# Recurrence stage of a two-block network: each group of products spread over all four quarters of the matmul array, in jobs of four chunks

## The chip, the cores and the metric

One NeuronCore of a Trainium2 chip runs the whole program. TensorE (PE) multiplies, VectorE (DVE) and ScalarE (ACT) empty its results from PSUM and do the elementwise work, GpSimd (POOL) masks, SyncE (SP) issues most DMAs. The metric is the time on the device. Before the change it was 2411.75 us, the median of three runs (2410.09 to 2411.97).

## The reference

Two transformer-like blocks on 512 tokens of width 1024, all in float32. The part that matters here is the RWKV-7 mixer of the first block: 16 heads, each with a 64x64 state that is updated for every token.

```python
def step(state, inp):
    r_t, w_t, k_t, v_t, aa_t, bb_t = inp
    sa = jnp.einsum('bhvk,bhk->bhv', state, aa_t)
    state = state * w_t[:, :, None, :] + sa[..., None] * bb_t[:, :, None, :] + v_t[..., None] * k_t[:, :, None, :]
    return state, jnp.einsum('bhvk,bhk->bhv', state, r_t)

state0 = jnp.zeros((b, RWKV_HEADS, RWKV_HEAD_DIM, RWKV_HEAD_DIM), f32)
_, y = lax.scan(step, state0, (tm(r_h), tm(w_h), tm(k_h), tm(v_h), tm(-kk), tm(kk * a_h)))
```

Around it stand attention, projections, gates, a convolutional feed-forward, and a second block with latent attention and a mixture of experts. None of these is touched.

## The kernel before

The kernel does not scan token by token. It cuts the 512 tokens into eight chunks of 64 and turns the recurrence into 64x64 matrix products for each chunk and head. The heads are taken in four rounds, which the code calls `q`. A round has four heads: two pairs, `s` = 0 and 1, and in each pair two heads, `e` = 0 and 1, one in partitions 0 to 63 and one in 64 to 127.

A round begins with projections (line 661, six of them with eight 128x512 matmuls each) and elementwise preparation. Then come the products, by name:

- transposes of the operands by a product with a 64x64 identity: `tv`, `tat`, `tbh`, `tkh`;
- the chunk matrices `ab`, `abT`, `akT`, `rbT`, `rkT`, which DVE masks as it empties them (lines 2052 and 2113 to 2120);
- the inverse of a triangular 64x64 matrix, built in five levels (2, 4, 8, 16, 32). A level makes `y` from a block mask of the matrix (masked by POOL, line 1912) and the inverse so far, then adds one product to the inverse (`x`) and one to its transpose (`xT`);
- `w1`, `sav`, `z`, `r`, `y0`, `g`, `h`, which turn the inverse into what the chunks hand on. `y0` and `h` add two products into one result.

In the code a job is one name and one pair `s`: `per_chunk` (line 766) issues eight chunks times two heads, 16 matmuls of 64x64 by 64x64, all into one PSUM bank of 512 columns. Head `e` = 0 reads partitions 0 to 63 and writes partitions 0 to 63; head `e` = 1 does the same in the upper half. So a job uses two of the four 64x64 quarters of the array, the two on its diagonal. Each matmul of float32 stands in the trace as two weight loads and two matmuls: two passes.

Four PSUM banks serve these jobs, 4 and 5 for `s` = 0 and 6 and 7 for `s` = 1, used in turn by the place of the name in the list `PRODUCTS`. A job therefore waits until the job of the same pair two names earlier has been emptied; four jobs can be under way. The list also says who empties a name: "A" is ACT, a copy (line 1456), and "D" is DVE, a mask or an addition (lines 2052, 2056). PE, ACT and DVE each take the jobs in the order in which the code lists them. PE signals `made` after each job, ACT and DVE signal `emptA` and `emptD`, and PE waits for these counts before it reuses a bank or reads a result.

After the last job of a round PE goes on to the next round's projections at once. The DMAs of the stage that follows the four rounds are issued when all jobs are emptied.

Of the kernel before, what the change touches and what calls it, by code (L numbers as in the profile page):

```python
# [95 lines left out]
for _name, _k in PHASES:  # L96
# [13 lines left out]
PRODUCTS = [("lora", "A"), ("ssq", "A"), ("bonus", "D"), ("tv", "A"), ("tat", "A"), ("tbh", "A"), ("tkh", "A"),  # L110
            ("ab", "D"), ("abT", "D"), ("akT", "D"), ("rbT", "D"), ("rkT", "D")]
for _b in LEVELS:
    PRODUCTS += [(f"y{_b}", "A")] + ([(f"x{_b}", "D")] if _b != LEVELS[-1] else []) + [(f"xT{_b}", "D")]
PRODUCTS += [("w1", "A"), ("sav", "A"), ("z", "A"), ("r", "D"), ("y0", "A"), ("g", "D"), ("h", "A")]
PNAMES = [n for n, _ in PRODUCTS]
PER_QUAD = {e: 2 * sum(e in who for _, who in PRODUCTS) for e in "AD"}


def product_bank(name, sub):

    return 4 + 2 * sub + PNAMES.index(name) % 2


def emptied(quad, product, sub, engine):

    i = PNAMES.index(product)
    n = 2 * sum(engine in who for _, who in PRODUCTS[:i])
    if engine in PRODUCTS[i][1]:
        n += sub + 1
    else:  # L130
        n += 0
    return quad * PER_QUAD[engine] + n
# [17 lines left out]
def build(nc, a, stop=99):  # L150

    with ExitStack() as ctx:
# [48 lines left out]
        tmp = [[area(20480 + (s * 14 + i) * T, T) for i in range(14)] for s in range(2)]  # L201
        LOW = area(34816, T)
# [215 lines left out]

        pairs = [(qt, hp) for qt in (3, 2, 1, 0) for hp in range(4)]
# [52 lines left out]
        def _(sp):  # L472
# [52 lines left out]
            sp.wait_ge(made, 8 * len(PRODUCTS))  # L525
# [121 lines left out]
        def _(pe):  # L647
# [90 lines left out]
            made_n = [0]  # L738

            def product(q, name, s, body, dep=()):  # L740
                i = made_n[0]
                made_n[0] += 1
                assert PNAMES[(i // 2) % len(PRODUCTS)] == name and i % 2 == s

                idx = (i // 2) % len(PRODUCTS)
                held = [(q, PNAMES[idx - 2])] if idx >= 2 else [(q, PNAMES[0])] if idx else [(q - 1, PNAMES[-1]), (q - 1, PNAMES[-2])]
                for pq, pn in held:
                    for e, sm in (("A", emptA), ("D", emptD)):
                        if pq >= 0 and e in PRODUCTS[PNAMES.index(pn)][1]:
                            pe.wait_ge(sm, emptied(pq, pn, s, e))  # L750
                for d in dep:
                    for e, sm in (("A", emptA), ("D", emptD)):
                        if e in PRODUCTS[PNAMES.index(d)][1]:
                            pe.wait_ge(sm, emptied(q, d, s, e))
                b = product_bank(name, s)
                last = body(b, 9 + 4 * s - b)
                last.then_inc(made, 1)
# [12 lines left out]
            for q in range(4):  # L770
# [14 lines left out]
                for s in range(2):  # L785
                    j = 2 * q + s

                    def lora(A, B, j=j):
                        pe.matmul(ps[:, A, :], W2A2[0:64, j * P:j * P + P], LOW[0:64, :], start=True, stop=True)
                        return pe.matmul(ps[:, B, :], W2A2[64:128, j * P:j * P + P], LOW[64:128, :], start=True, stop=True)  # L790
                    product(q, "lora", s, lora)
                m = slot()
                projected(m, 0, 2)
                for s in range(2):
                    pe.wait_ge(chan, 6 * q + 1 + s)
                    product(q, "ssq", s, lambda A, B: pe.matmul(ps[:, A, :], headones, tmp[s][10], start=True, stop=True))
# [4 lines left out]
                for s in range(2):  # L801
                    pe.wait_ge(chan, 6 * q + 3 + s)
                    product(q, "bonus", s, lambda A, B: pe.matmul(ps[:, A, :], headones, tmp[s][10], start=True, stop=True))
                pe.wait_ge(freed["D"], BEFORE["rkv"]["D"] + 6 * q + 6)
                for s in range(2):
                    t_ = tmp[s]
                    product(q, "tv", s, lambda A, B: per_chunk(A, [(t_[2], eye64)]))
                for name, b in (("tat", 6), ("tbh", 5), ("tkh", 3)):
                    for s in range(2):
                        t_ = tmp[s]  # L810
                        pe.wait_ge(chan, 6 * q + 5 + s)
                        product(q, name, s, lambda A, B: per_chunk(A, [(t_[b], eye64)]))
                for name, l, x in (("ab", 6, 4), ("abT", 4, 6), ("akT", 8, 6), ("rbT", 4, 0), ("rkT", 8, 0)):
                    for s in range(2):
                        t_ = tmp[s]
                        product(q, name, s, lambda A, B: per_chunk(A, [(t_[l], t_[x])]))
                nlev = len(LEVELS)
                for li, b in enumerate(LEVELS):
                    prev = ("ab", "abT") if li == 0 else (f"x{LEVELS[li - 1]}", f"xT{LEVELS[li - 1]}")
                    mb = 6 if li % 2 == 0 else 8  # L820
                    for s in range(2):
                        t_ = tmp[s]
                        pe.wait_ge(maskp, q * 2 * nlev + 2 * li + s + 1)
                        product(q, f"y{b}", s, lambda A, B: per_chunk(A, [(t_[mb], t_[2])]), dep=prev)
                    if b != LEVELS[-1]:
                        for s in range(2):
                            t_ = tmp[s]
                            product(q, f"x{b}", s, lambda A, B: per_chunk(A, [(t_[3], t_[4])]), dep=(f"y{b}",))
                    for s in range(2):
                        t_ = tmp[s]  # L830
                        product(q, f"xT{b}", s, lambda A, B: per_chunk(A, [(t_[4], t_[3])]), dep=(f"y{b}",))
                fin = f"xT{LEVELS[-1]}"
                for s in range(2):
                    t_ = tmp[s]
                    product(q, "w1", s, lambda A, B: per_chunk(A, [(t_[11], t_[1])]), dep=(fin,))
                for s in range(2):
                    t_ = tmp[s]
                    product(q, "sav", s, lambda A, B: per_chunk(A, [(t_[3], t_[4])]), dep=("w1",))
                for s in range(2):
                    t_ = tmp[s]  # L840
                    product(q, "z", s, lambda A, B: per_chunk(A, [(t_[3], t_[7])]), dep=())
                for s in range(2):
                    t_ = tmp[s]
                    product(q, "r", s, lambda A, B: per_chunk(A, [(t_[5], t_[12])]), dep=("z",))
                for s in range(2):
                    t_ = tmp[s]
                    product(q, "y0", s, lambda A, B: per_chunk(A, [(t_[2], t_[12]), (t_[1], t_[13])]), dep=("sav",))
                for s in range(2):
                    t_ = tmp[s]
                    product(q, "g", s, lambda A, B: per_chunk(A, [(t_[5], t_[9])]))  # L850
                for s in range(2):
                    t_ = tmp[s]
                    product(q, "h", s, lambda A, B: per_chunk(A, [(t_[9], t_[2]), (t_[10], t_[1])]))
# [548 lines left out]
        def _(act):  # L1402
# [45 lines left out]
            np_ = len(PRODUCTS)  # L1448

            def made_wait(q, name, s):  # L1450
                act.wait_ge(made, 2 * np_ * q + 2 * PNAMES.index(name) + s + 1)

            def empty_copied(q, name, s, dst):

                made_wait(q, name, s)
                act.activation(dst, ps[:, product_bank(name, s), :], ACT.Copy).then_inc(emptA, 1)  # L1456

            for q in range(4):
                if q:
                    act.wait_ge(made, 2 * np_ * q)  # L1460
                    act.wait_ge(emptD, PER_QUAD["D"] * q)
                for s in range(2):
                    j = 2 * q + s
                    made_wait(q, "lora", s)
                    act.activation(tmp[s][3], ps[:, 4 + 2 * s, :], ACT.Sigmoid, bias=col("w0", j)).then_inc(act_link, 1)
# [20 lines left out]
                for s in range(2):  # L1486
                    made_wait(q, "ssq", s)
                    act.activation(tmp[s][10], ps[:, product_bank("ssq", s), :], ACT.Sqrt, bias=ZERO).then_inc(emptA, 1)
# [1208 lines left out]
```

## Time and profile before

| what | value |
| --- | --- |
| median of the three runs | 2411.75 us |
| the profiled execution: span from first to last instruction | 2412.6 us |
| PE busy | 2214.5 us, 92% |
| DVE busy | 1143.3 us, 47% |
| ACT busy | 737.0 us, 31% |
| POOL busy | 217.7 us, 9% |
| share of line 766 (the 64x64 products) in the costliest PE groups | 227.7 + 36.2 us |

The page has no other time for the profiled execution than its span, which is 0.85 us above the median of the runs. Busy time of PE counts each matmul to its modelled end, so a busy PE can hold fewer matmuls than it could. The view of stretches gives a table of busy times and the clock granted to TensorE; 1.00 is the higher of its two levels (2.4 GHz) and 0.50 the lower (1.2 GHz). The chain of waits is the chain of work that ended last, followed back.

### The profile page before, as it was taken

How to read it: one execution, taken by the hardware profiler on the slowest of the kernel's cores; microseconds unless marked ns; L12 is line 12 of the kernel's file. 1: busy time of each engine (PE TensorE's matmuls, PEld its weight loads, DVE VectorE, ACT ScalarE, POOL GpSimd, SP SyncE). 2: the span in 40 equal slices, each digit the busy share in tenths (PEclk: the TensorE clock that was granted, in tenths of full speed). 3: DMA queues.
4: the chain of work that ended last, by engine and by line, in shares of the span. 5: the costliest groups of instructions: out<-in, count | busy, mean ns of one | idle time of the engine just before them, and what ended most of it. 6: DMA issues, size and time to landing. Idle time of an engine off the chain costs nothing.

```text
span 2412.6 us, 41218 instructions
## 1 busy us (share of the span) xinstructions
PE 2214.5 (92%) x17720; PEld 1576.1 (65%) x17720; DVE 1143.3 (47%) x2011; ACT 737.0 (31%) x1107; POOL 217.7 (9%) x97
## 2 busy tenths in 40 slices
PE   7999898989989999988989999979899999699994
PEld 5485858585436889765668888857645677456563
DVE  4545454543657565344567774243355643511113
ACT  2323222221441222254343332252234532422222
POOL 0020202020000000000123434410000000000001
PEclk9999999999989999999999999989999999899997
DMA  8201010102446566200423332245120133479994
GB/s 254 88 4 48 8 40 17 39 18 85 146 140 227 163 204 187 64 1 18 140 70 92 100 87 96 96 76 143 31 83 18 44 101 105 181 290 405 404 417 167
DMA packets 216315, 295.27 MB, mean 122 GB/s; under 512 B 7640, under 2 KB 191872, under 8 KB 207968
## 3 DMA queue, kind: packets, MB, share of 16 engines
q1 hardware_dynamic: 210784, 274.85, 33.8%
q0 software_dynamic: 3072, 9.74, 1.9%
q10 hardware_dynamic: 2304, 8.39, 0.9%
q8 instruction: 125, 2.05, 0.4%
q14 instruction: 30, 0.25, 0.0%
HBM read 279.84 MB, written 13.11 MB: 121 GB/s over the span
## 4 chain that ended last, share of the span: by engine, by line
PE 79%; DVE 8%; ACT 5%; DMA 4%; issue 2%; SPq 1%; POOL 0%; POOLq 0%; ACTq 0%; DVEq 0%
PE ps L661 11%; PE ps L1148 10%; PE ps L766 10%; PE ps L989 8%; PE ps L957 6%; PE ps L1179 5%; PE ps L1359 4%; PE ps L1206 3%; PE ps L1013 3%; DMA ring<-in_w_up 3%; PE ps L1043 2%; PE ps L1059 2%; PE ps L1332 2%; PE ps L1130 2%; PE ps L1380 2%
## 5 line engine op out<-in xcount | busy, mean ns | idle before, releaser
L766 PE MATMUL ps<-arena 64*64 64x64 f32 x7168 | 227.7, 222 | 15.4 <-POOL arena L1912 8.8
L766 PEld LDWEIGHTS ps<-arena 64*64 64x64 f32 x7168 | 222.5, 138 | 20.2 <-POOL arena L1912 9.6
L661 PE MATMUL ps<-hT,ring 128*128 128x512 f32 (+1 forms) x480 | 212.7, 599 | 3.1 <-ACT hT L1430 2.4
L1918 POOL TENSOR_TENSOR w_low<-ring,w_high 128x2048 fp32r<-128x2048 f32 x22 | 102.0, 4634 | 828.3 <-ACT w_high L1672 828.3
L661 PEld LDWEIGHTS ps<-hT,ring 128*128 128x128 f32 (+1 forms) x480 | 89.9, 189 | 120.3 <-issue 117.6
L1148 PE MATMUL ps<-h_high,w_low 128*128 128x512 f32 x352 | 140.1, 398 | 7.1 <-DVE h_low L2333 7.0
L1148 PE MATMUL ps<-h_low,w_high 128*128 128x512 f32 x352 | 140.6, 399 | 0.0
L1148 PE MATMUL ps<-h_high,w_high 128*128 128x512 f32 x352 | 140.0, 398 | 0.0
L1456 ACT ACTIVATE arena<-ps 128x512 f32<-128x512 f32 x104 | 62.1, 597 | 211.5 <-PE ps L766 201.3
L2239 DVE CUSTOM_DVE_ANT_0 arena<-ps,arena 128x256 f32<-128x256 f32 (+3 forms) x160 | 67.0, 468 | 124.8 <-PE ps L1059 124.7
L2056 DVE TENSOR_TENSOR arena<-ps,arena 128x512 f32<-128x512 f32 x88 | 60.9, 692 | 119.4 <-PE ps L766 119.2
L1359 PE MATMUL ps<-ring,arena 128*64 128x256 f32 x960 | 110.4, 380 | 2.8 <-DMA ring<-in_w_up 2.0
L2355 DVE TENSOR_TENSOR rstd<-arena 128x512 f32<-128x512 f32 x22 | 98.8, 4492 | 16.7 <-ACT arena L1714 16.7
L989 PE MATMUL ps<-h_high,w_low 128*128 128x512 f32 x256 | 102.8, 402 | 3.2 <-issue 3.2
L661 PE MATMUL ps<-arena,ring 128*128 128x512 f32 (+1 forms) x208 | 95.3, 613 | 10.8 <-DVE arena L2444 6.4
L1614 ACT ACTIVATE arena<-arena,small 128x384 f32<-128x384 f32 (+6 forms) x96 | 68.0, 708 | 111.7 <-DVE small L2247 111.7
L989 PE MATMUL ps<-h_low,w_high 128*128 128x512 f32 x256 | 102.0, 399 | 0.0
L989 PE MATMUL ps<-h_high,w_high 128*128 128x512 f32 x256 | 101.6, 397 | 0.0
L1359 PEld LDWEIGHTS ps<-ring,arena 128*64 128x64 f32 x960 | 72.8, 137 | 43.7 <-issue 7.7
L1912 POOL TENSOR_TENSOR arena<-arena,const 128x512 f32<-128x512 f32 x40 | 49.6, 1270 | 474.5 <-DVE arena L2052 450.4
L1991 DVE SCALAR_TENSOR_TENSOR arena<-arena,small 128x256 f32<-128x256 f32 x168 | 81.4, 485 | 14.4 <-DMA arena<-in_w_ada 8.9
L1148 PEld LDWEIGHTS ps<-h_high,w_low 128*128 128x128 f32 x352 | 66.5, 189 | 26.7 <-issue 7.3
(410 smaller groups left out, 4397.3 us busy)
## 6 DMA issues: line engine op xcount, KB each, us to landing
ring<-in_w_in SPq DMA_DIRECT2D x54, 1024.0 KB, 5.3
arena<-in_w_ada SPq DMA_DIRECT2D x80, 512.0 KB, 4.0
arena<-in_w_down SPq DMA_DIRECT2D x32, 1024.0 KB, 9.2
ring<-in_w_gate SPq DMA_DIRECT2D x30, 1024.0 KB, 9.5
ring<-in_w_up SPq DMA_DIRECT2D x30, 1024.0 KB, 11.0
ring<-in_w_up SPq DMA_DIRECT2D x44, 512.0 KB, 5.0
ring<-in_w_down SPq DMA_DIRECT2D x8, 1024.0 KB, 5.0
y_scratch<-arena ACTq DMA_DIRECT2D x16, 512.0 KB, 7.8
```

Source lines behind the costliest of these rows:

```text
L661: mm = pe.matmul(dst, w[:, k, hf * P:hf * P + width], rhs(k), start=(start and k == 0), stop=(stop and k == kts - 1))
L766: mm = pe.matmul(ps[r, bank, cc], l[r, cc], x[r, 0:64] if x is eye64 else x[r, cc], start=(i == 0), stop=(i == len(terms) - 1))
L957: mm = pe.matmul(ps[:, bank, :], w_[:, k, hf * P:hf * P + P], x_, start=(k == 0 and i_ == 0), stop=(k == n_ - 1 and i_ == 2))
L989: mm = pe.matmul(ps[:, bank, :], w_[:, k, hf * P:hf * P + P], x_[:, k, :], start=(k == 0 and i_ == 0), stop=(k == KT - 1 and i_ == 2))
L1013: mm = pe.matmul(ps[:, hh % 4, tt * 256:tt * 256 + 256], x_[:, k, tok:tok + P], w_[:, k, :], start=(k == 0 and i_ == 0), stop=(k == KT - 1 ...
L1148: mm = pe.matmul(ps[:, (2 * (m - first) + g) % 4, :], w_[:, k, :], x_[:, k, :], start=(k == 0 and i_ == 0), stop=(k == KT - 1 and i_ == 2))
L1179: mm = pe.matmul(ps[:, hh % 4, :], w_[:, k, hf * P:hf * P + P], x_, start=(kt == 0 and i_ == 0), stop=(kt == FT - 1 and i_ == 2))
L1206: mm = pe.matmul(ps[:, o % 4, :], w_[:, k, hf * P:hf * P + P], x_[:, k, :], start=(k == 0 and i_ == 0), stop=(k == KT - 1 and i_ == 2))
L1359: mm = pe.matmul(ps[e * SLOTS:(e + 1) * SLOTS, 2 + part, 0:256], XE[:, j, k, e * SLOTS:(e + 1) * SLOTS], w[:, k, :], start=(k == 0), stop= ...
L1918: pool.tensor_tensor(W_LOW[:, slot_, :], ring[:, slot_, :], W_HIGH[:, j % 2, :].bitcast(F32), ALU.subtract).then_inc(w_low, 1)
L1991: ins = stt(ACC[:, j % 5, :], w[:, k, :], c[k], ACC[:, j % 5, :], ALU.mult, ALU.add)
L2355: tt(val, sil[:, jj % 2, :], cvt[jj % 2][1], ALU.mult).then_inc(dve_link, 1)
```

## The change

A job is now one name and one half `g` of the chunks: four chunks, but of all four heads. For a chunk the code issues the two heads of pair 0 and then the two heads of pair 1. The results of pair 0 go to the partition half that they were read from. The results of pair 1 cross: head 0 reads partitions 0 to 63 and writes 64 to 127, head 1 reads 64 to 127 and writes 0 to 63. So the four heads of a chunk stand in the four different quarters. Pair 0 writes one bank and pair 1 the next, 256 columns each, and a job holds two banks. A job waits until the job two before it is emptied, whatever its name; two jobs can be under way.

Since crossing swaps the halves of pair 1, each product has to read operands that stand in the same half. Two names, `tat` and `xT32`, are made without crossing (`crossed=False`), so that the second pair returns to its own halves; they use two quarters. The transposed inverse is no longer updated by a product of its own with the old transpose. It is now a transpose (`T1`, `T2`, `T4`, `T8`, `T16`, a product with the identity) of the inverse, which takes the place of `xT2` to `xT16`. A round has 31 names and 62 jobs where it had 30 names and 60 jobs.

```diff
+FRONT = [("tv", "A"), ("ab", "D"), ("tbh", "A"), ("abT", "D"), ("tat", "A"), ("akT", "D"), ("tkh", "A"), ("rbT", "D"),
+         ("T1", "A"), ("rkT", "D")]
+for _i, _b in enumerate(LEVELS):
+    CHAIN += [(f"y{_b}", "A")] + ([(f"T{LEVELS[_i - 1]}", "D")] if _i else [])
+    CHAIN += [(f"x{_b}", "D")] if _b != LEVELS[-1] else [("w1", "A"), (f"xT{_b}", "D")]
+BACK = [("sav", "A"), ("z", "D"), ("y0", "A"), ("r", "D"), ("h", "A"), ("g", "D")]
+def job_bank(name, part):
+    return 4 + 2 * (JOB_AT[name, part] % 2)
...
-                held = [(q, PNAMES[idx - 2])] if idx >= 2 else [(q, PNAMES[0])] if idx else [(q - 1, PNAMES[-1]), (q - 1, PNAMES[-2])]
...
-            def per_chunk(bank, terms):
-                for c in range(NCH):
...
-                        for e in range(2):
-                            r = slice(e * 64, e * 64 + 64)
-                            mm = pe.matmul(ps[r, bank, cc], l[r, cc], x[r, 0:64] if x is eye64 else x[r, cc],
-                                           start=(i == 0), stop=(i == len(terms) - 1))
+            def job(q, name, part, body):
+                i = JOB_AT[name, part]
+                if q or i >= 2:
+                    e, n_ = job_emptied(q if i >= 2 else q - 1, (i - 2) % NJOBS)
+                    pe.wait_ge(emptied_by[e], n_)
+                body(job_bank(name, part)).then_inc(made, 1)
+            def tiles(bank, g, terms, crossed=True):
+                for c in range(4 * g, 4 * g + 4):
+                    cc = slice(c * C, c * C + C)
+                    for i, (l, x) in enumerate(terms):
+                        for s in range(2):
+                            for e in range(2):
+                                r = slice(e * 64, e * 64 + 64)
+                                o = slice(64 - e * 64, 128 - e * 64) if s and crossed else r
+                                mm = pe.matmul(ps[o, bank + s, c % 4 * C:c % 4 * C + C], tmp[s][l][r, cc],
+                                               eye64[r] if x is eye64 else tmp[s][x][r, cc],
+                                               start=(i == 0), stop=(i == len(terms) - 1))
...
+                product(q, "tv", [(2, eye64)])
+                pe.wait_ge(chan, 6 * q + 6)
+                product(q, "ab", [(6, 4)])
+                product(q, "tat", [(6, eye64)], crossed=False)
...
+                    if li:
+                        product(q, before, [(2, eye64)], after=(f"x{LEVELS[li - 1]}",))
+                    if b != LEVELS[-1]:
+                        product(q, f"x{b}", [(3, 4)], after=(f"y{b}", before))
+                    else:
+                        product(q, "w1", [(11, 1)], after=("tv", "akT"))
+                        product(q, f"xT{b}", [(4, 3)], after=(f"y{b}", before), crossed=False)
...
-            def empty_copied(q, name, s, dst):
-                made_wait(q, name, s)
-                act.activation(dst, ps[:, product_bank(name, s), :], ACT.Copy).then_inc(emptA, 1)
+            def empty_copied(q, name, dst):
+                for g in range(2):
+                    made_wait(q, name, g)
+                    act.activation(dst(g), pair_bank(name, g), ACT.Copy).then_inc(emptA, 1)
...
-                            lk.done(tt(chunks(t_[3]), chunks(t_[5]), rep(cst("pair1T"), NCH), ALU.mult))
-                            tt(chunks(t_[3]), chunks(t_[3]), rep(eye64, NCH), ALU.add).then_inc(emptD, 1)
+                for name, d, mask in (("abT", 5, "upper"), ("akT", 11, "upper"), ("rbT", 12, "upto"), ("rkT", 13, "upto")):
+                    empty_masked(q, name, d, mask)
```

On PE, the products of one round before. A row with `const` in its source is a transpose, a product with the identity; L803 are the two matmuls of the bonus term.

```order
L803 MATMUL ps<-arena,const 128x512 x2
L766 MATMUL ps<-const,arena 64x64 x128
L766 MATMUL ps<-arena 64x64 x896
```

The same place of the changed kernel.

```order
L824 MATMUL ps<-arena,const 128x512 x2
L779 MATMUL ps<-const,arena 64x64 x32
L779 MATMUL ps<-arena 64x64 x32
L779 MATMUL ps<-const,arena 64x64 x32
L779 MATMUL ps<-arena 64x64 x32
```

The pattern of these last four rows goes on: `tv`, `ab`, `tbh`, `abT` and so forth, a transpose (emptied by ACT) and a chunk matrix (emptied by DVE) in turn, two jobs of 16 matmuls each. Before, the four transposes came first, 128 matmuls in a row, and all the rest behind them.

On DVE, from the masking of `abT` to the adding of the levels, before:

```order
L2118 TENSOR_TENSOR arena<-ps,const 128x512 [waits made]
L2119 TENSOR_TENSOR arena<-arena,const 128x512 [waits dve_link]
L2120 TENSOR_TENSOR arena<-arena,const 128x512 [waits dve_link]
L2052 TENSOR_TENSOR arena<-ps,const 128x512 [waits made] x6
L2056 TENSOR_TENSOR arena<-ps,arena 128x512 [waits made] x20
```

The same stretch of the changed kernel; `made` is PE's signal after a job.

```order
L2122 TENSOR_TENSOR arena<-arena,const 128x2x256 [waits dve_link]
L2058 TENSOR_TENSOR arena<-ps,const 128x2x256 [waits made] x8
L2063 TENSOR_TENSOR arena<-ps,arena 128x2x256 [waits made] x2
L2068 COPY arena<-ps 128x2x256 [waits made] x2
L2063 TENSOR_TENSOR arena<-ps,arena 128x2x256 [waits made] x2
L2068 COPY arena<-ps 128x2x256 [waits made] x2
```

The three operations for each pair of `abT` are one operation for each half. In the levels an added row of `xT` has become a copy (`T`). Every operation still handles 512 elements in each partition, now 256 from each of two banks.

## Rows read from the trace of the kernel before

**Rows 1.** The page, busy us, share of the span, instructions.
```profile
PE 2214.5 (92%) x17720; PEld 1576.1 (65%) x17720; DVE 1143.3 (47%) x2011; ACT 737.0 (31%) x1107; POOL 217.7 (9%) x97
```
**Rows 2.** The page, costliest groups: busy, mean ns, idle before.
```profile
L766 PE MATMUL ps<-arena 64*64 64x64 f32 x7168 | 227.7, 222 | 15.4 <-POOL arena L1912 8.8
...
L1456 ACT ACTIVATE arena<-ps 128x512 f32<-128x512 f32 x104 | 62.1, 597 | 211.5 <-PE ps L766 201.3
...
L2056 DVE TENSOR_TENSOR arena<-ps,arena 128x512 f32<-128x512 f32 x88 | 60.9, 692 | 119.4 <-PE ps L766 119.2
L1359 PE MATMUL ps<-ring,arena 128*64 128x256 f32 x960 | 110.4, 380 | 2.8 <-DMA ring<-in_w_up 2.0
```
**Rows 3.** Stretches, four rounds from the DVE wait on: length, then busy, PEclk.
```profile
122.29:190.17 67.88, 63.65 (x1985) 62.47 (x1985) 27.19 (x41) 14.93 (x25) 12.41 (x10) 0.95 0.02 4
...
487.14:554.62 67.48, 64.11 (x1985) 62.92 (x1985) 27.20 (x41) 14.93 (x25) 12.38 (x10) 0.95 0.02 4
sum 270.16, PE 254.73 PEld 249.65 DVE 108.78 ACT 59.70 POOL 49.56; mean PE 63.68 PEld 62.41 DVE 27.19 ACT 14.93 POOL 12.39
```
**Rows 4.** Timeline of PE, first round: start, length, count, idle before.
```profile
117.16 2.08 PE L766 MATMUL ps<-const,arena 64*64 64x64 f32 x64
122.29 7.36 PE L766 MATMUL ps<-const,arena 64*64 64x64 f32 x192 [3.05 <-DVE arena L2106]
...
142.75 12.57 PE L766 MATMUL ps<-arena 64*64 64x64 f32 x363 [2.21 <-POOL arena L1912]
155.73 11.74 PE L766 MATMUL ps<-arena 64*64 64x64 f32 x376 [0.41 <-issue]
```
**Rows 5.** Timeline of DVE, front of the first round.
```profile
121.46 1.28 DVE L2106 TENSOR_TENSOR arena<-ps,arena 128x512 f32<-128x512 f32 x2
```
**Rows 6.** Timeline of ACT, copies near the end of the second round.
```profile
299.46 0.60 ACT L1456 ACTIVATE arena<-ps 128x512 f32<-128x512 f32 x1 [0.34 <-PE ps L766]
300.39 0.60 ACT L1456 ACTIVATE arena<-ps 128x512 f32<-128x512 f32 x1 [0.34 <-PE ps L766]
```
**Rows 7.** Chain of waits, 128 to 148 us: start, length, what.
```profile
127.98 2.62 PE ps L766 x89
130.60 0.02 issue
130.62 0.70 DVE arena L2113
...
136.78 0.70 DVE arena L2120
137.49 0.04 issue
137.53 3.04 PE ps L766 x96
```
**Rows 8.** Timeline of PE: two matmuls in the two row halves.
```profile
204.10 0.69 PE L789 MATMUL ps<-arena 64*128 64x512 f32 x1
204.10 0.69 PE L790 MATMUL ps<-arena 64*128 64x512 f32 x1
204.63 0.59 PE L789 MATMUL ps<-arena 64*128 64x512 f32 x1
204.64 0.59 PE L790 MATMUL ps<-arena 64*128 64x512 f32 x1
```
**Rows 9.** Groups by form: a full-width matmul of 256 columns.
```profile
L1232 PE MATMUL ps<-ring,arena 128*128 128x256 f32 x16 | 3.7, 386 | 0.0
```
**Rows 10.** Stretches: length, busy PE, PEld, DVE, ACT, POOL, then PEclk.
```profile
122.60:126.02 3.42, 3.42 (x72) 3.42 (x69) 0.14 (x1) 0.85 (x2) 0.00 (x0) 0.50 0.00 0
...
1081.00:1135.00 54.00, 43.14 (x481) 33.87 (x478) 29.42 (x164) 28.63 (x68) 0.00 (x0) 1.00 0.01 2
```
**Rows 11.** Stretches: a half-busy PE and what follows it.
```profile
582.00:586.80 4.80, 2.23 (x6) 0.68 (x4) 3.21 (x7) 0.00 (x0) 0.00 (x0) 1.00 0.48 153
586.80:597.00 10.20, 9.04 (x10) 2.85 (x10) 4.82 (x11) 0.00 (x0) 0.00 (x0) 0.50 0.62 197
```

More of the change, by code:

```diff
@@ L107, with job_made, job_emptied @@
 GATE_BANKS, OUT_BANKS = (1, 3), (0, 2, 4, 5)
[L110 to L132, printed above, removed]
+JOBS = [("lora", 0, "A"), ("lora", 1, "A"), ("ssq", 0, "A"), ("ssq", 1, "A"), ("bonus", 0, "D"), ("bonus", 1, "D")]
+FRONT = [("tv", "A"), ("ab", "D"), ("tbh", "A"), ("abT", "D"), ("tat", "A"), ("akT", "D"), ("tkh", "A"), ("rbT", "D"),
+         ("T1", "A"), ("rkT", "D")]
+CHAIN = []
+for _i, _b in enumerate(LEVELS):
+    CHAIN += [(f"y{_b}", "A")] + ([(f"T{LEVELS[_i - 1]}", "D")] if _i else [])
+    CHAIN += [(f"x{_b}", "D")] if _b != LEVELS[-1] else [("w1", "A"), (f"xT{_b}", "D")]
+BACK = [("sav", "A"), ("z", "D"), ("y0", "A"), ("r", "D"), ("h", "A"), ("g", "D")]
+JOBS += [(n, g, e) for n, e in FRONT + CHAIN + BACK for g in range(2)]
+NJOBS = len(JOBS)
+JOB_AT = {(n, g): i for i, (n, g, _) in enumerate(JOBS)}
+PER_QUAD = {e: sum(who == e for _, _, who in JOBS) for e in "AD"}
+def job_made(quad, name, part):
+    return quad * NJOBS + JOB_AT[name, part] + 1
+def job_bank(name, part):
+    return 4 + 2 * (JOB_AT[name, part] % 2)
+def job_emptied(quad, i):
+    engine = JOBS[i][2]
+    return engine, quad * PER_QUAD[engine] + sum(who == engine for _, _, who in JOBS[:i + 1])
 class Link:
@@ L770, in _, with product @@
+                return mm
+            def product(q, name, terms, after=(), crossed=True):
+                for g in range(2):
+                    for d in after:
+                        await_emptied(q, d, g)
+                    job(q, name, g, lambda bank: tiles(bank, g, terms, crossed))
             for q in range(4):
@@ L795, in _ @@
                     pe.wait_ge(chan, 6 * q + 1 + s)
-                    product(q, "ssq", s, lambda A, B: pe.matmul(ps[:, A, :], headones, tmp[s][10], start=True, stop=True))
+                    job(q, "ssq", s, lambda bank: pe.matmul(ps[:, bank, :], headones, tmp[s][10], start=True, stop=True))
                 projected(m, 1, 3)
@@ L802, in _ @@
                     pe.wait_ge(chan, 6 * q + 3 + s)
-                    product(q, "bonus", s, lambda A, B: pe.matmul(ps[:, A, :], headones, tmp[s][10], start=True, stop=True))
+                    job(q, "bonus", s, lambda bank: pe.matmul(ps[:, bank, :], headones, tmp[s][10], start=True, stop=True))
                 pe.wait_ge(freed["D"], BEFORE["rkv"]["D"] + 6 * q + 6)
-                for s in range(2):
-                    t_ = tmp[s]
-                    product(q, "tv", s, lambda A, B: per_chunk(A, [(t_[2], eye64)]))
@@ L808, in _ @@
[L808 to L816, printed above, removed]
@@ L832, in _ @@
[L832 to L841, printed above, removed]
@@ L842, in _ @@
[L842 to L850, printed above, removed]
```

209 lines of the change are left out of this document (102 added, 107 removed).

## The prediction

> **What bounds the kernel now.** I read the page first. PE is busy for 92% of the span [rows 1], and the 64x64 products of line 766 are its costliest group; ACT and DVE stood idle in front of the copies and additions that empty them for 201.3 and 119.2 us, and both times the releaser is PE [rows 2]. So in this stage PE is late and the emptying engines are early. The table of stretches says how much there is to win: from the moment at which DVE lets PE go on to the last product, the four rounds take 270.16 us in all, 67.5 us each, of which PE is busy 63.7, DVE 27.2, ACT 14.9 and POOL 12.4 us [rows 3]. The timeline shows the same as long rows of line 766 with gaps of 0.4 to 3.05 us between them [rows 4].
>
> Next, what a job costs. The first two jobs (`tv`) are 64 passes in 2.08 us [rows 4], and a matmul's modelled end lies some 0.2 us behind the last start. That leaves 1.87 us for 64 passes: 29 ns a pass, 0.93 us a job of 32. ACT's copies confirm it: they start 0.93 us apart, 0.60 us of copy and 0.34 us of waiting for PE [rows 6]. Each pass streams 64 columns and loads its own weights. Two quarters work, so one quarter takes a pass every 58 ns.
>
> **Do four quarters work side by side?** No row shows four. The pairs that it is made of do show. Two matmuls in different row halves, which write the same partitions in two banks, start at the same 204.10 us and both take their second pass 0.53 us later [rows 8]; run in turn they would start one behind the other. Two matmuls in different column halves, each streaming its own data through all rows (line 1359), need 110.4 us for 960 passes of 256 columns, 115 ns each [rows 2]; the full-width form with as many columns needs 3.7 us for 16, 231 ns each [rows 9]. So column halves overlap fully too, and the second case asks as much of each partition's reads as four quarters do, the first as much of its writes. I take four at once: a quarter still takes 58 ns for a pass, a job of 32 passes takes 8 x 58 ns = 0.47 us. The bounds are 0.47 and today's 0.93; nothing in the rows makes a job in four quarters shorter than a quarter's own eight passes.
>
> **The sum.** With jobs this short PE no longer sets the pace, because only two jobs can be under way: a job waits for the job two before it to be emptied, which is the same half of the previous name. So a name costs the whole loop, and both halves run in its shadow:
> - from the emptying to PE's first weight load 0.04 us where one wait stands in the way [rows 7], up to 0.41 us by the longest such `issue` gap [rows 4]; I take 0.10, near the former, since most jobs carry one to three waits of which the last one counts;
> - filling 0.47 us;
> - from the last start to the copy 0.2 us of tail and 0.02 [rows 7];
> - emptying 0.60 us on ACT, 0.69 on DVE [rows 2]. The copies now read two banks, 512 elements as before. The new DVE copy (`T`, `z`) has no row; between 0.60, as on ACT, and 0.70 like every DVE operation of this size [rows 7], I take 0.69.
>
> That is 1.39 us for a name that ACT empties and 1.48 for one of DVE. 14 names of ACT give 19.5 us, 17 of DVE 25.2 us, together 44.6. On top come 0.7 for the second operation of `ab` [rows 7], 0.9 for the double terms of `y0` and `h`, 0.9 because `tat` and `xT32` stay in two quarters, together 47.1 us. At the end the second half of the last name adds some 0.8 us and the last emptying, which PE need not await, takes 0.9 away.
>
> What lies beside: DVE has 34 jobs of 0.69 us and little more, some 27 us, ACT 28 of 0.60, some 17, POOL the same ten masks, 12.4 us in all, issued a level ahead; POOL's first mask now follows `akT` and not `rkT`, so the 2.21 us gap [rows 4] goes. The gaps of the three-operation `abT` [rows 7] go as well. In exchange `tv`, which PE did while it waited for DVE [rows 4], now waits for the bonus term to be emptied [rows 5] and lies behind that point; it is in the sum as a name. The projections and preparation between rounds stay as they are.
>
> The clock: PE now starts a round after 3.05 us of idling, and then runs at 0.50 for 3.4 us [rows 4, 10]. That stays, and the thin front of the round may prolong it. Where PE was busy 43.14 of 54 us, 80%, it kept 1.00 [rows 10]; after a stretch in which it was busy 2.23 of 4.80 us, it fell to 0.50 [rows 11]. In the new stage PE shows about 2 x (0.47 + 0.2) of 1.45 us, about 90%, so I expect the higher level through the levels and charge 1.5 us a round for the front (one to two windows like the one in rows 10, in which a job takes double).
>
> A round then takes 47 + 1.5 = some 49 us in place of 67.5. Four rounds save 4 x 18.5 = 74 us: 2412.6 - 74 = 2338.6 in the profile, and 0.85 less as the median of the runs, 2338. By itself this case spans 2322 to 2350: 45.5 us a round (0.04 for the release, no price for the clock) to 52.
>
> **Rivals.**
>
> Issue-bound passes. Four quarters want 128 passes with their weight loads in the 1.87 us in which PE now issues 64; today's sustained best is 29 ns a pass. Single starts stand 0.00 to 0.01 us apart [rows 8], which speaks for a faster supply, but no long run shows it. If the supply stops at three quarters of today's interval or a little above, 22 to 25 ns, a job takes 0.70 to 0.80 us, each of 31 names 0.23 to 0.33 us more, a round 56 to 60 with the clock: 2366 to 2382.
>
> The Trainium skill ("TensorE: Matmul & The Clock Gate", Back-to-back issue gap) gives about 25 ns as an issue floor for matmuls of 1 to 64 columns. By that rule it would be the upper end of this rival, near 2382; the 29 ns average of the trace lies above the floor and so agrees with it, and only the close single starts speak against it.
>
> Two by two. The second pair starts when the first has finished, for instance because both quarters that write one partition half exclude each other. A job stays 0.93 us. Then the loop is 0.1 + 0.93 + 0.22 + 0.65 = 1.90 for two jobs, hardly over PE's own 1.87; 31 names make 59, the extras 3.5 and the clock 1.5: 64, and four rounds save 14 us: 2397. Rows 8 speak against it.
>
> The lower clock (the slower side). Short jobs with a wait behind each could drop PE to 0.50 for the whole stage, as behind the half-busy stretch [rows 11]. A job then takes 0.93 instead of 0.47 and its tail 0.1 more: 0.56 a name, 17 us, 1.9 us for the uncrossed and double jobs, a round 47 + 19 = 66; and the projections behind it run at half speed for one or two windows of 3.4 us, 1.7 to 3.4 us a round. That is 68 to 70 us, up to 10 us slower in all: 2420. It decides if the low level covers the stage and reaches into the projections; if it covers half of the stage, 2338 + 4 x 9 = 2374. For it speaks that the loads on each quarter are thin, against it the 80% stretch in rows 10.
>
> **Chances.** Four quarters and a high clock 0.67; issue-bound 0.12; two by two 0.09; the clock low for about half of the stage 0.06; low throughout, slower, 0.06. The range 2320 to 2383 takes in the first case but for its edges, the second, and the half-low clock, about 0.8. Faster by over 0.2% (4.8 us, about what a measurement of this kernel can tell from no change) 0.89, within 0.2% 0.04, slower 0.07: the last from the low clock throughout and a share of surprises.
>
> **What would show it.** Step by step, in the changed kernel's profile: the 64x64 products come at about 15 ns a pass inside a job and a job's 32 passes span 0.5 us (29 ns: two by two; 22 to 25: issue). PE's idle time in front of these products grows from some 15 us to over 60, released in turn by ACT copies and DVE additions; PE takes over ACT's and DVE's role as the one that waits. Copies of one engine for neighbouring names stand some 2.9 us apart, two names. The four stretches from the bonus term to the last product are 49 us each and the stretches between them unchanged at 54 us (487.14 - 122.29 us less the first three rounds, 270.16 - 67.48, is 162.2 for three [rows 3]). PEclk in the stage stays above 0.9. The new DVE copy takes 0.6 to 0.7 us. The forecast is wrong if a round takes over 52 us, or if something outside the rounds moves by more than a few us.

## The result, and the profile after

The changed kernel takes 2403.8 us (median of 20 runs, 2394.59 to 2416.82), the kernel before 2411.86 us in its runs beside them (20 runs, 2401.16 to 2415.89). The ratio is 0.9973, 95% interval 0.9963 to 0.9982: 0.3% faster. The forecast was 2338.0 with a range of 2320 to 2383. The sign is right, nine tenths of the gain did not come, and the time lies outside the range.

The page of the changed kernel: first the row that answers to [rows 1], then the groups that answer to those of line 766 [rows 2], in which line 779 now issues all products, and the queue that carries instructions.

```profile
PE 2134.4 (89%) x17976; PEld 1487.9 (62%) x17976; DVE 1136.5 (47%) x2003; ACT 736.4 (31%) x1107; POOL 217.8 (9%) x97
...
L779 PE MATMUL ps<-arena 64*64 64x64 f32 x6144 | 142.1, 236 | 49.3 <-issue 27.9
...
L779 PE MATMUL ps<-const,arena 64*64 64x64 f32 x2304 | 60.3, 245 | 35.5 <-DVE arena L2118 20.2
...
q8 instruction: 126, 2.06, 0.4%
```

PE is busy for 80 us less, 60 of them in the four rounds (254.73 us before, 194.93 now), as four quarters at once should bring. But in front of the products of line 779 it now stands idle for 49.3 + 35.5 us, and the largest releaser of the first group is neither ACT nor DVE but `issue`: time in which the engine waited for nothing that the profile shows. The four rounds, cut as in [rows 3] (length, busy PE, PEld, DVE, ACT, POOL, then PEclk):

```profile
121.85:184.59 62.74, 45.92 (x2112) 40.82 (x2113) 25.19 (x38) 16.72 (x28) 12.50 (x10) 0.97 0.02 4
238.68:305.74 67.06, 49.01 (x2112) 43.63 (x2112) 25.47 (x38) 16.63 (x28) 12.55 (x10) 0.90 0.02 4
359.84:424.47 64.63, 50.43 (x2112) 45.04 (x2113) 24.87 (x38) 16.40 (x28) 12.50 (x10) 0.86 0.02 4
478.56:543.58 65.02, 49.58 (x2113) 44.58 (x2113) 24.90 (x38) 16.28 (x28) 12.46 (x10) 0.88 0.02 4
sum 259.45, PE 194.93 PEld 174.07 DVE 100.43 ACT 66.02 POOL 50.01; mean PE 48.73 PEld 43.52 DVE 25.11 ACT 16.51 POOL 12.50
```

A round takes 64.9 us on average where it took 67.5 and where I expected 49. The four together give 10.7 us less than before. The stretches between them are as they were, 54.1 us (184.59 to 238.68): `tv` has moved behind the wait for the bonus term, but that wait ends no later. The rest of the program scatters by some us from one execution to the next: in this profiled execution, the shortest of the 20, it was 9.1 us less than before (2392.8 - 259.45 against 2412.6 - 270.16), in another one, shown below, 4.0 us more (2404.2 - 257.74). The gain to be explained is thus the 11 to 12 us of the rounds, of which the medians show 8.1.

What PE waits for in this part of the program (us in total, times, longest):

```profile
PE ps L779 <- issue: 31.9, 45, 1.8
PE ps L779 <- DVE arena L2118: 20.2, 4, 5.1
PE ps L779 <- ACT arena L1462: 10.2, 37, 0.3
PE ps L779 <- DVE arena L2063: 7.7, 19, 1.3
PE ps L779 <- DVE arena L2068: 5.1, 13, 0.4
```

Before, the same view had 1.6 us of `issue` in four waits. The timeline of PE in the first round shows where they lie (start, length, count, idle before):

```profile
133.53 0.69 PE L779 MATMUL ps<-const,arena 64*64 64x64 f32 x32
134.44 0.56 PE L779 MATMUL ps<-const,arena 64*64 64x64 f32 x21 [0.22 <-DVE arena L2058]
135.42 0.39 PE L779 MATMUL ps<-const,arena 64*64 64x64 f32 x10 [0.41 <-issue]
...
138.16 0.56 PE L779 MATMUL ps<-const,arena 64*64 64x64 f32 x20 [0.25 <-DVE arena L2058]
139.11 0.39 PE L779 MATMUL ps<-const,arena 64*64 64x64 f32 x11 [0.39 <-issue]
...
180.03 2.19 PE L779 MATMUL ps<-arena 64*64 64x64 f32 x127 [1.23 <-issue]
183.84 0.82 PE L779 MATMUL ps<-arena 64*64 64x64 f32 x34 [1.61 <-issue]
```

The first row is a job as forecast: 32 passes in 0.69 us, of which some 0.2 are the tail. The next job breaks off after 21 passes, in the middle, where no semaphore stands. It goes on at 135.42. The next break ends at 139.11, then come 142.52, 146.50, 150.49, 154.07 and so on; in the last two rows, where PE runs almost without a wait, 127 passes lie from one break to the next. A pass is two instructions, a weight load and a matmul, and each of PE's waits for a semaphore, a few in a block, is one more. Counted so, the gaps on `issue` in the trace lie 256 instructions apart, or a multiple of 256, to within two. There are 14 of these blocks from 131.69 to 183.84, 3.73 us each, at a granted clock of 1.00.

### The profile page after: what moved, and what is told of

It reads as the page before. It is cut to its first block, busy times and chain, and to the rows that moved or that the text cites. A ratio compares the mean times of both kernels' runs of the same rounds, so it can differ in the third digit from the quotient of the medians.

```text
span 2392.8 us, 41700 instructions
## 1 busy us (share of the span) xinstructions
PE 2134.4 (89%) x17976; PEld 1487.9 (62%) x17976; DVE 1136.5 (47%) x2003; ACT 736.4 (31%) x1107; POOL 217.8 (9%) x97
## 4 chain that ended last, share of the span: by engine, by line
PE 76%; DVE 9%; ACT 6%; issue 4%; DMA 4%; SPq 1%; POOL 0%; POOLq 0%; ACTq 0%; DVEq 0%
PE ps L678 12%; PE ps L1150 10%; PE ps L991 8%; PE ps L779 6%; PE ps L959 6%; PE ps L1181 5%; PE ps L1361 4%; PE ps L1208 3%; PE ps L1015 3%; PE ps L1045 2%; DMA ring<-in_w_up 2%; PE ps L1334 2%; PE ps L1061 2%; PE ps L1132 2%; PE ps L1382 2%
## 5 line engine op out<-in xcount | busy, mean ns | idle before, releaser
L779 PE MATMUL ps<-arena 64*64 64x64 f32 x6144 | 142.1, 236 | 49.3 <-issue 27.9
L779 PEld LDWEIGHTS ps<-arena 64*64 64x64 f32 x6144 | 125.3, 147 | 64.2 <-issue 53.6
L779 PE MATMUL ps<-const,arena 64*64 64x64 f32 x2304 | 60.3, 245 | 35.5 <-DVE arena L2118 20.2
L1710 ACT ACTIVATE arena<-ps,cols 128x512 f32<-128x512 f32 x44 | 34.2, 778 | 159.1 <-PE ps L1150 159.1
```

Source lines behind the costliest of these rows:

```text
L779: mm = pe.matmul(ps[o, bank + s, c % 4 * C:c % 4 * C + C], tmp[s][l][r, cc], eye64[r] if x is eye64 else tmp[s][x][r, cc], start=(i == 0), ...
```

## The experiments

The theory after this reading: PE's instructions arrive in blocks of 256, and a block can't be had in less than some 3.5 to 3.7 us. Its rivals are that four quarters don't really work side by side, and that the loop of fill, tail and emptying costs more than I had worked out.

**The supply by itself.** Ahead of `tv`, each round issues 1024 more matmuls that wait for nothing, in a different form in each round: (columns, in four quarters or in two).

```diff
+                if name == "tv" and part == 0:
+                    run(job_bank(name, part), *RUNS[q])
+            RUNS = [(64, True), (64, False), (128, True), (16, True)]
+            def run(bank, n_, crossed):
+                for i in range(256):
+                    ...
+                            pe.matmul(ps[o, bank + (s if crossed else 0), 0:n_], tmp[s][2][r, cc], tmp[s][2][r, 0:n_], start=True, stop=True)
```

> The changed kernel with 1024 extra 64x64-weight matmuls, without any wait among them, in front of the first transpose of each round; their results are overwritten. Round 1: 64 columns, four quarters. Round 2: 64 columns, two quarters. Round 3: 128 columns, four quarters. Round 4: 16 columns, four quarters. Each set is 2048 passes, 4096 instructions (weight load and matmul). Supply theory: TensorE's instructions arrive in blocks of 256, and a block cannot take less than some 3 to 3.6 us, whatever its matmuls cost. Then the sets of 64 and of 16 columns in four quarters take the same time, 47 to 58 us, with a pause inside at every 256 instructions; the set in two quarters takes 60 us as in the kernel before. Loop theory (the pace is set by releasing, filling and emptying banks, and TensorE itself is free): 64 columns in four quarters take 30 us, 16 columns less than that, 15 to 20 us, and no pauses.

It took 2639.51 us, beside 2407.69 for the kernel before on the same chip. The four added runs of 2048 passes, alone (length, busy PE, busy PEld, PEclk), in the order of the list:

```profile
122.21:178.82 56.61, 36.12 (x2047) 34.15 (x2048) 0.94 0.02 5
295.10:357.71 62.61, 62.48 (x2047) 62.26 (x2048) 0.96 0.02 4
477.02:536.98 59.96, 59.25 (x2047) 57.92 (x2048) 0.97 0.02 4
656.07:714.71 58.64, 56.54 (x2047) 55.54 (x2048) 0.50 0.02 4
```

And in PE's timeline the first of them, then rows of the third (128 columns) and of the fourth (16 columns, at the lower clock):

```profile
129.91 2.09 PE L782 MATMUL ps<-arena 64*64 64x64 f32 x128 [1.19 <-issue]
133.38 2.10 PE L782 MATMUL ps<-arena 64*64 64x64 f32 x128 [1.37 <-issue]
136.84 2.09 PE L782 MATMUL ps<-arena 64*64 64x64 f32 x128 [1.37 <-issue]
140.30 2.10 PE L782 MATMUL ps<-arena 64*64 64x64 f32 x128 [1.37 <-issue]
144.04 2.10 PE L782 MATMUL ps<-arena 64*64 64x64 f32 x128 [1.64 <-issue]
...
509.49 27.66 PE L782 MATMUL ps<-arena 64*64 64x128 f32 x994 [0.31 <-issue]
...
679.72 21.83 PE L782 MATMUL ps<-arena 64*64 64x16 f32 x768 [0.42 <-issue]
701.96 7.37 PE L782 MATMUL ps<-arena 64*64 64x16 f32 x256 [0.41 <-issue]
```

Nothing is waited for here, and in the first run PE still stops, after 310 passes and from then on after exactly 128, every time. Inside a block the passes run at (2.09 - 0.2) / 127 = 15 ns each, 60 ns for one quarter: the quarters do work side by side, and the first rival falls. From block to block it takes 3.46 to 3.74 us in these rows, and 4.01 once further on. So this form, which would need some 30 us by the array, took 56.61.

The other forms say less than I had hoped, since the array alone holds them most of the time. A pass of 128 columns in four quarters takes 28 ns (27.66 us for 994), and one of 16 columns at the lower clock no less (7.37 - 0.2 us for 256); by themselves 2048 of either would fill up to 57 us. They took 59.96 and 58.64, with short stops of 0.3 to 0.4 us, and these too lie a multiple of 128 passes apart. Whether 16 columns at the higher clock would also take 57 us, as the supply theory has it, no run shows, since that run was at 0.50 from end to end.

The form in two quarters, with 62.61, is held by the array, and it lies just 11% above the first. That is the trap: a pass in two quarters takes 29 to 31 ns, and the supply gives one each 3.46 / 128 to 3.74 / 128 = 27 to 29 ns. The kernel before stood close to both limits at once.

The Trainium skill ("Runtime: NRT & Kernel Launch", Instruction fetch mechanics) says that an engine's instructions are refilled in blocks of 16 KiB, 256 of them, through a DMA queue of their own, and that crossing a block boundary is mostly hidden. The block size agrees with this trace. The hiding does not: in the first run a crossing leaves PE idle for 1.2 to 1.6 us in the rows shown, since 256 instructions are used up in some 2 us.

The queue's own view fits. From 132 to 184 us of the changed kernel, 14 packets for 14 blocks, 16 KB each:

```profile
DMA packets 14, 0.23 MB, mean 4 GB/s; under 512 B 0, under 2 KB 0, under 8 KB 0
...
q8 instruction: 14, 0.23, 1.8%
```

At 4 GB/s and 1.8% this is no matter of bandwidth. A packet is in transit for some 1.1 us of a block's 3.73 (an estimate: 1.8% of 16 engines' 52 us, over 14 packets). The packet records of the unwaited run say the same: the ten from 124.10 on take 0.9 to 1.4 us each and start 3.3 to 4.1 us apart, so no two overlap. Around one of them, PE resumes at 133.38, the packet runs from 134.53 to 135.48, and PE resumes again at 136.84. So one block is fetched at a time, and the limit is a latency of which the transfer is some 30%; what the rest is made of, no run here takes apart.

**Half the instructions, the same array time.** Each matmul of the stage takes two chunks' columns with the first chunk's weights, so there are half as many. The loads of the second chunk are left out, and its products with them.

```diff
-                for c in range(4 * g, 4 * g + 4):
+                for c in range(4 * g, 4 * g + 4, 2):
+                    two = slice(c * C, c * C + 2 * C)
...
-                                mm = pe.matmul(ps[o, bank + s, c % 4 * C:c % 4 * C + C], tmp[s][l][r, cc],
-                                               eye64[r] if x is eye64 else tmp[s][x][r, cc],
+                                mm = pe.matmul(ps[o, bank + s, c % 4 * C:c % 4 * C + 2 * C], tmp[s][l][r, cc],
+                                               EYE2[r] if x is eye64 else tmp[s][x][r, two],
```

> The changed kernel with each two chunks' matmuls made one of 128 columns with the first chunk's weights (the second chunk's result is therefore not the right one): the array streams the same columns, the instructions of the 64x64 products are half as many, jobs, copies and waits are the same. Supply theory: the pauses go, a round falls from 63 to 67 us to the loop's own 47 to 50, the span by some 60 us to about 2335. Loop theory: nothing of the loop has changed, a round stays within 2 us of what it was, the span within 10 us. If the clock were the reason, a round would stay as well.

It took 2349.38 us, beside 2407.69 for the kernel before on the same chip. The first two rounds and the sum of four:

```profile
123.20:174.10 50.90, 43.70 (x1056) 33.05 (x1056) 25.65 (x38) 16.73 (x28) 12.40 (x10) 0.96 0.01 3
228.23:279.80 51.57, 45.34 (x1056) 34.02 (x1056) 25.85 (x38) 16.73 (x28) 12.41 (x10) 0.92 0.01 3
...
sum 204.95, PE 178.32 PEld 135.31 DVE 102.90 ACT 66.91 POOL 49.63; mean PE 44.58 PEld 33.83 DVE 25.72 ACT 16.73 POOL 12.41
```

And what PE waits for:

```profile
PE ps L782 <- DVE arena L2121: 20.3, 4, 5.1
PE ps L782 <- ACT arena L1465: 9.0, 38, 0.4
PE ps L782 <- DVE arena L2066: 4.6, 19, 0.3
```

With the same jobs, the same emptying and the same columns, the waits on `issue` are gone and a round takes 51.2 us. That is the loop that the forecast worked out, 2 us longer than its 49. So the second rival, a mis-sized loop, has 9 us (204.95 against 4 x 49), and the instruction count has nearly all of 259.45 - 204.95 = 54.5 us. Not quite all, as a pass of 128 columns takes the array a little less than two of 64: a job spans 0.67 us with its tail in place of 0.69, which over 31 names and four rounds is some 2.5 us.

**The kernel before with half the instructions.** The same edit in the kernel before, to see whether it too was held by the supply. Again the second chunk of each two isn't computed.

```diff
-                for c in range(NCH):
+                for c in range(0, NCH, 2):
...
-                            mm = pe.matmul(ps[r, bank, cc], l[r, cc], x[r, 0:64] if x is eye64 else x[r, cc],
+                            mm = pe.matmul(ps[r, bank, two], l[r, cc], EYE2[r] if x is eye64 else x[r, two],
```

> The kernel before with each two chunks' matmuls made one of 128 columns with the first chunk's weights (the second chunk's result is therefore not the right one). It halves the instructions of the 64x64 products; two quarters still stream every column. Supply theory: before the change a block took 3.73 us of array time, a little more than its supply needs, so halving the instructions brings only the shorter pass time, 109 ns for 128 columns against 2 x 58 ns: 3 to 5 us a round, 15 to 20 us in all, where the same edit took 55 us off the changed kernel. If the supply had bound the kernel before as well, it would fall as far as that.

2391.11 us, beside 2406.59: 15.5 us less. Its rounds are 250.08 us in place of 270.16, with 992 passes of 128 columns in 60 us of busy PE, 59 to 60 ns each, 30 ns for 64 columns; before, 1985 passes took 63.65, 32 ns each [rows 3]. Most of these 20 us are the array's own. Within undisturbed jobs the starts in the two traces lie 54.6 ns apart for 128 columns and 29.2 ns for 64, so a round has 992 x (58.4 - 54.6) ns = 3.8 us less to stream, 15 us in four. What is left for the supply in that kernel is 5 us in four rounds at most, some 1 us a round. Where the edit took 55 us from the changed kernel's rounds, it took 20 here.

**Two quarters, everything else as changed.** The second pair doesn't cross.

```diff
-                                o = slice(64 - e * 64, 128 - e * 64) if s and crossed else r
+                                o = slice(64 - e * 64, 128 - e * 64) if False else r
```

> The changed kernel without crossing: both pairs write the half that they read, so each job uses two quarters and takes 0.93 us (the operands of pair 1 stand in the wrong halves for some products). Supply theory: a block of 256 instructions takes 3.73 us in two quarters and hardly less in four, so crossing buys little: a round takes 64 to 70 us, 0 to 5 us more than with crossing. Loop theory, where four quarters save half of each filling: a round takes 14 to 16 us more than with crossing, near 80.

Nothing is left out by this edit after all: if no name crosses, every operand stays in the half in which its product reads it, and the expectation's remark on wrong halves doesn't hold. 2416.43 us, beside 2407.69. The first round and the sum:

```profile
121.51:189.43 67.92, 67.10 (x2112) 66.10 (x2112) 25.87 (x38) 16.72 (x28) 12.44 (x10) 0.98 0.01 4
...
sum 273.78, PE 269.32 PEld 264.10 DVE 102.92 ACT 66.87 POOL 49.79; mean PE 67.33 PEld 66.02 DVE 25.73 ACT 16.72 POOL 12.45
```

So the new order of jobs with its added name costs 3.6 us (273.78 against 270.16), and crossing gives back 14.3 (to 259.45). PE is busy throughout at 32 ns a pass, and `issue` shows 0.9 us in all: what the array does in its own time hides the supply.

**Half of the emptying.** In rounds two to four, ACT's copies and DVE's operations handle 256 of a job's 512 elements (but for `ab`, `y0`, `h`, `r` and `g`); the rest of each result is left out. The first round is the control.

```diff
+                w_ = 256 if q == 0 or name == "y0" else 128
...
-                    act.activation(dst(g), pair_bank(name, g), ACT.Copy).then_inc(emptA, 1)
+                    act.activation(dst(g)[:, :, 0:w_], pair_bank(name, g)[:, :, 0:w_], ACT.Copy).then_inc(emptA, 1)
```

> The changed kernel in which, from the second round on, ACT and DVE empty only half of the columns of a job (the rest keeps old values), except for y0, h, r and g: a copy or addition takes 0.3 to 0.4 us in place of 0.6 to 0.7. The first round is whole and serves as the control. Loop theory: each of some 26 names becomes 0.3 us shorter, a round loses 8 us. Supply theory: TensorE then waits longer for its next block instead; only the part of a block before its packet is asked for gets shorter, a round loses 1 to 4 us and the idle time that TensorE spends on nothing the profile shows grows.

2397.54 us. The control, one of the others, and PE's waits:

```profile
123.17:188.52 65.35, 47.87 (x2112) 42.78 (x2112) 25.43 (x38) 16.72 (x28) 12.49 (x10) 0.92 0.02 4
242.63:305.68 63.05, 45.36 (x2112) 40.72 (x2113) 18.30 (x38) 11.59 (x28) 12.52 (x10) 0.95 0.02 4
...
PE ps L779 <- issue: 45.8, 50, 1.9
...
PE ps L779 <- ACT arena L1463: 3.8, 13, 0.3
```

DVE's work in a round fell by 7.1 us and ACT's by 5.1, the round by 2.3 to 2.8. PE's waits for ACT fell from 10.2 to 3.8 us, and those on `issue` rose from 31.9 to 45.8. The waits for ACT and for lines 2063 and 2068 fell by 12 us in all and `issue` rose by 14: most of what a faster emptying frees is handed to the next block boundary. If the loop set the pace, 26 names with 0.21 us (ACT) or 0.25 us (DVE) less each would have made a round 6 us shorter. The clock was not the same in these rounds either (0.90 to 0.95), so this run speaks less clearly than the halved instructions.

**Fewer instructions, whole computation.** Where two names use the same left operand (`abT` and `rbT`, `akT` and `rkT`, `sav` and `z`, `r` and `g`), one weight load now serves both, and one matmul streams 128 columns, 64 of each. A round has 1856 passes in place of 2112 and 27 jobs a half in place of 31. The emptying operations are the same but for their engines: `T1` moves to DVE, `z` to ACT.

```diff
+            def twin_tiles(bank, g, l, lo, hi):
...
+                            mm = pe.matmul(out[o, :, c % 4 * C:c % 4 * C + C], tmp[s][l][r, cc],
+                                           TMP4[r, s, lo:hi + 1:hi - lo, cc], start=True, stop=True)
...
-                product(q, "abT", [(4, 6)])
+                twin(q, "abT", 4, 0, 6)
```

> The changed kernel, whole and with the same results, with fewer instructions: where two names use the same weights (abT and rbT, akT and rkT, sav and z, r and g) one job makes both, each matmul streaming 2 x 64 columns from two tiles, and the two results fill the whole of each of the job's two banks. A round has 54 jobs in place of 62, and 3712 instructions of 64x64 products in place of 4224, 12% less; the columns streamed are the same. Supply theory: two blocks of 256 fewer a round, 2 x 3.5 to 3.8 us, a round near 57 in place of 64 to 65, the whole 25 to 30 us less than the changed kernel, about 2375, 1.5% under the kernel before. Loop theory: four loops fewer, each name merged saves a release and a fill latency but doubles its emptying on one engine, 1 to 3 us a round, the whole 4 to 12 us less.

2383.17 us (median of 6, 2371.05 to 2386.72), the kernel before 2406.59 (17 runs) beside it: 0.9894, interval 0.9869 to 0.9919. Its rounds:

```profile
123.08:180.94 57.86, 42.91 (x1855) 38.22 (x1856) 25.50 (x39) 15.90 (x27) 12.51 (x10) 0.97 0.02 4
235.19:296.81 61.62, 46.04 (x1856) 41.05 (x1856) 25.37 (x39) 15.72 (x27) 12.49 (x10) 0.91 0.02 4
351.06:413.01 61.95, 48.24 (x1855) 43.05 (x1856) 25.31 (x39) 15.71 (x27) 12.46 (x10) 0.85 0.02 4
467.26:526.24 58.98, 45.33 (x1857) 39.90 (x1857) 25.12 (x39) 15.53 (x27) 12.45 (x10) 0.93 0.02 4
```

The changed kernel was timed again in the same series.

> The changed kernel unaltered, beside the one with shared weights on the same chip: 2395 to 2410 us, 0.1 to 0.5% under the kernel before; a second profile shows the same pauses at every 256 instructions, a round of 62 to 67 us.

2400.22 us (median of 12, 2392.09 to 2412.0), ratio 0.9976, interval 0.9955 to 0.9997: the first result again. Its four rounds:

```profile
sum 257.74, PE 189.97 PEld 169.53 DVE 99.64 ACT 65.84 POOL 49.98; mean PE 47.49 PEld 42.38 DVE 24.91 ACT 16.46 POOL 12.50
```

Shared weights bring 17 us more (2400.22 - 2383.17), and the rounds show it: 240.41 us against 257.74. That lies between the 25 to 30 us that I expected of the supply theory and the 4 to 12 of the loop theory. A round is 4.3 us shorter for two blocks fewer, where the supply alone would give 2 x 3.73 = 7.5. PE still waits 24 us on `issue` (34.2 in the changed kernel of this series). So 10 of the 17 us are seen as waits on the supply that went; the version also has eight jobs fewer a round, and what they are worth by themselves was not measured.

## Why the prediction was wrong, step by step

**Four quarters side by side: right.** 15 ns a pass inside a block, 0.47 us of filling and 0.69 with the tail, and PE busy 80 us less. The rival of two by two falls with it. The new DVE copy takes 0.69 us, as taken: 40 operations of line 2068 in 26.9 us of busy time.

**The loop: right in kind, small in size.** The sum said 1.39 and 1.48 us a name and 49 us a round; without the supply's share it is 51.2. In that experiment names follow each other at 1.51 us (five of them from 136.70 to 144.25). It explains 9 of the 63 us by which the rounds missed (259.45 against 196).

**A job of 0.47 us, one behind the other: the step that failed.** The bounds of a job were "0.47 and today's 0.93", both set by the array. I read 29 ns a pass in the kernel before as the time of the array alone and halved it. It is the array's time, but the supply's time lies right beneath it, at 27 to 29 ns, and doesn't halve. I had this as the rival of issue-bound passes and sized it wrongly twice. Its chance was 0.12, because two starts stood 0.00 to 0.01 us apart [rows 8]; such a pair tells how fast instructions leave a block that is there, and nothing of how fast blocks come. And its price ended at 25 ns a pass, 56 to 60 us a round and 2382, although the only long runs of the trace showed 29. At 3.73 us a block, 16.5 blocks make 61.5 us, and the four rounds 246 of the 259.45 measured. With the supply at today's interval the rival would have read 61.5 us and the clock's 1.5, 63 a round and 2394. Even that is 10 us below the measured 2403.8, since a round took 64.9: PE's waits for ACT and DVE are not wholly hidden behind the supply. The rival that came nearest in number, two by two with 2397, did so by luck: its mechanism, 29 ns a pass inside a job, is refuted by the 15.

The same holds for the page's rule that I set beside it, some 25 ns as the floor for small matmuls ("TensorE: Matmul & The Clock Gate", Back-to-back issue gap, in the Trainium skill). Across four quarters the trace shows 15 ns inside a block and 27 to 29 over many, so the page's figure agrees with neither, and the measurement decides.

**The sign that was in the rows.** The row of 376 passes in [rows 4] starts behind 0.41 us on `issue`, in a stretch where no wait had to be met. I took it for the longest latency of a release. It lay at a block boundary: the next gap on `issue` in that trace, at 167.84, comes 768 instructions later, three times 256 (PE's instructions in the trace, its waits counted). The two others, at 304.98 and 417.16, come a further 5376 and 3839 later, 21 and 15 times 256 to within one. The kernel before already touched the limit, though it lost little by it: the four gaps are 1.6 us in all, and by the half-instruction version the supply cost it at most 5 us.

**What bounds PE next: wrong.** I expected ACT copies and DVE additions to release it in turn. They do, but 31.9 us of `issue` came on top, more than ACT's 10.2 and DVE's 7.7 and 5.1 together. Copies of neighbouring ACT names (135.91, 139.59, 143.02, 147.01 in ACT's timeline) stand 3.4 to 4.0 us apart, not 2.9. "PE idle over 60 us in front of the products" came true at 85, and it would have been a poor test: the amount fits both theories, only the releaser tells them apart.

**The clock: lower than charged, its cost small beside the supply's.** PEclk in the rounds was 0.97, 0.90, 0.86 and 0.88, not above 0.9 throughout. With two levels, 0.86 means that 28% of the third round, some 18 us, ran at the lower one, where I had charged one or two stretches of 3.4 us. Three stretches, of 14 blocks in the first round and of 6 and 5 in the second:

```profile
131.69:183.84 52.15, 36.98 (x1769) 32.65 (x1769) 20.36 (x30) 13.73 (x23) 12.50 (x10) 1.00 0.02 4
253.61:276.56 22.95, 15.19 (x758) 13.24 (x759) 8.80 (x13) 5.97 (x10) 10.02 (x8) 1.00 0.02 4
276.56:299.46 22.90, 16.43 (x631) 14.77 (x631) 6.72 (x10) 4.69 (x8) 0.00 (x0) 0.85 0.02 4
```

At full clock a block takes 3.73 and 3.83 us, at 0.85 it takes 4.58. That is some 4 us of the second round's 67.06; the third and fourth round take 1.9 and 2.3 us more than the first, of which the clock's part was not measured. Both forms of the clock rival fail: the low level covers neither the stage nor half of it. The stretches between rounds stayed at 54 us, and POOL's and `abT`'s gaps went, as said.

**Open.** What the latency of a block consists of; why the time outside the rounds differs by up to 13 us between two profiled executions of the same kernel; and what makes a block take 3.46 us in one place and 4.01 in another of the first unwaited run.

## What to carry to other kernels

Before an engine is made faster at work in many small instructions, divide the instructions of the stage by the rate at which the engine has been seen to get them over thousands in a row: here a block of 256 in 3.5 to 3.75 us, 14 to 15 ns an instruction. When that bound lies close to the present time, filling idle parts of the array gains nothing, and the same work in fewer instructions does (one weight load for two streams: 17 us, together with fewer jobs; half the instructions: 54 us in the rounds). Waits named `issue` that recur after the same number of instructions, in the middle of work that waits for nothing, are this limit's mark, even while they are short and rare.

## What the runs showed of the hardware that I had not expected

- PE stops after every 256 instructions, once they run faster than they come: 64-column passes in four quarters that waited for nothing idled 1.19 to 1.64 us at each block in the rows shown, with a period of 3.46 to 3.74 us. Where a pass itself took 28 ns (128 columns, or 16 at a clock of 0.50), stops of 0.3 to 0.4 us were left.
- Four 64x64 quarters ran at their full rate together, 15 ns a pass for 64 columns with its own weights, with results crossing partition halves in two of them.
- Two limits can be so close that either explains a trace: 29 to 31 ns a pass by the array in two quarters, 27 to 29 by the supply.
